# Input projection: gate slots first, waits per 128 tokens, values copied out of PSUM by ScalarE

## The diff under test

In all blocks but the last the order of the slots becomes 4, 5 (z), 0, 1, 2, 3 (xBC, dt), 6, 7 (v), 8 to 11 (q, k); the last block keeps its order. Buffers, loads and waits go by the position `p` in that order; convolution tiles, squares of x and loads of x keep their positions. In a block that begins with a gate slot TensorE waits for the low half of each token tile just ahead of that tile's group (`h_lo_done` is now four semaphores). The copies of v go from VectorE to ScalarE. `load_conv` waits for the stored tile that it reads, where it waited once for all. At the start the first gate slot is loaded ahead of the x tiles 1 to 3, and its high and low parts are made right after the first tile's; the odd transposes of block 0 use banks 2 and 3. One more block is written out in place of a turn of the loop.

```diff
@@ -81,7 +81,9 @@
-    USE = {4: 2, 6: 3, 8: 4, 10: 5}
+    USE = {6: 3, 8: 4, 10: 5}
+    Z_FIRST = (4, 5, 0, 1, 2, 3, 6, 7, 8, 9, 10, 11)
+    XBC_FIRST = tuple(range(SLOTS))
@@ -182,26 +184,46 @@
-        def wait_slot_used(eng, tb, s):
...
-            if s % 2 == 0 and s not in (2, 4):
-                eng.wait_ge(half_done, tb * 4 + (s - 4) // 2 if s >= 6 else tb * 4)
-            elif s in (2, 4):
-                eng.wait_ge(acc_ready[1], tb * USES + s // 2)
+        def is_last(tb):
+            return isinstance(tb, int) and tb == NTB - 1
...
+        def plan(tb):
...
+            return XBC_FIRST if is_last(tb) else Z_FIRST
...
+        def kind_at(tb, p):
...
+            return plan(tb)[p] if p < SLOTS else plan(tb + 1 if isinstance(tb, int) else 0)[p - SLOTS]
...
+        def z_use(tb):
+            return 2 if is_last(tb) else 0
...
+        def xbc_use(tb, ft):
+            return ft // 4 + (0 if is_last(tb) else 1)
...
+        def wait_slot_used(eng, tb, p):
...
+            if p % 2:
+                eng.wait_ge(acc_ready[3], tb * USES + p // 2)
+            elif p == 0:
+                eng.wait_ge(half_done, tb * 4)
+            elif plan(tb)[p - 2] < 4:
+                eng.wait_ge(acc_ready[1], tb * USES + p // 2)
...
-                eng.wait_ge(acc_ready[3], tb * USES + s // 2)
+                eng.wait_ge(half_done, tb * 4 + sum(k >= 4 and k % 2 == 0 for k in plan(tb)[:p - 1]))
...
-            with eng.Fori(1, NTB - 1) as tb:
+            with eng.Fori(1, NTB - 2) as tb:
...
+            body(NTB - 2, True, True)
...
-                return acc[:, 0:2].rearrange("p b (k c) -> p (b k) c", c=P)
+                return acc[:, 2:4].rearrange("p b (k c) -> p (b k) c", c=P)
@@ -247,12 +269,12 @@
-                if j == 0:
+                if not is_last(tb):
...
-                    if not isinstance(tb, int) or tb < NTB - 1:
-                        for u in range(TT):
-                            sp.wait_ge(ev_stored[u], 16 * ((tb + 1) * USES + 2))
-                    sp.wait_ge(halo_stored, 16 * 3)
+                    behind = tb + 1 if isinstance(tb, int) else 0
+                    sp.wait_ge(ev_stored[j % TT], 16 * ((tb + 1) * USES + xbc_use(behind, j) + 1))
+                    if j == 0:
+                        sp.wait_ge(halo_stored, 16 * 3)
@@ -260,16 +282,16 @@
+            load_slot(0, 0)
...
-            load_slot(0, 0)
...
-                    sp.wait_ge(ev_ready[u], tb * USES + USE[s - 1] + 1)
+                    sp.wait_ge(ev_ready[u], tb * USES + (z_use(tb) if s == 5 else USE[s - 1]) + 1)
@@ -393,12 +416,12 @@
-                for s in range(SLOTS):
-                    if s + 1 < SLOTS or more:
-                        split_slot(tb, s + 1)
+                for p, s in enumerate(plan(tb)):
+                    if p + 1 < SLOTS or more:
+                        split_slot(tb, p + 1)
...
-                            u, w = ft % 4, tb * USES + ft // 4
+                            u, w = ft % 4, tb * USES + xbc_use(tb, ft)
@@ -406,19 +429,25 @@
-                    if s > 0:
-                        for tile in convs(tb, s - 1, conv):
+                    if p > 0:
+                        for tile in convs(tb, p - 1, conv):
...
-                    for tile in convs(tb, s, conv):
+                    for tile in convs(tb, p, conv):
...
-                            w = tb * USES + USE[4]
+                            w = tb * USES + z_use(tb)
...
-                    if 4 <= s < 8 and more:
-                        x_squares(tb + 1, s - 4)
+                    if s == 7:
+                        for u in range(TT):
+                            w = tb * USES + USE[6]
+                            act.wait_ge(acc_ready[u], w + 1)
+                            act.wait_ge(ev_stored[u], 16 * w)
+                            act.copy(ev[:, u], acc[:, u]).then_inc(ev_ready[u], 1)
+                    if 4 <= p < 8 and more:
+                        x_squares(tb + 1, p - 4)
@@ -440,22 +469,21 @@
-            for u in range(TT - 1):
+            first_rstd(0)
+            split_slot(0, 0)
+            h_high(0, 0)
+            for u in range(1, TT):
...
-            h_high(0, 0)
-            first_rstd(TT - 1)
-            h_high(0, 1)
-            split_slot(0, 0)
-            h_high(0, 2)
-            h_high(0, 3)
+            for u in range(1, TT):
+                h_high(0, u)
...
-            def split_slot(tb, s):
-                par, n = s % 2, tb * (SLOTS // 2) + s // 2
+            def split_slot(tb, p):
+                par, n = p % 2, tb * (SLOTS // 2) + p // 2
@@ -512,16 +540,10 @@
-                for s in range(SLOTS):
-                    if s + 1 < SLOTS or more:
-                        split_slot(tb, s + 1)
-                    taps(convs(tb, s, conv))
-                    if s == 7:
-                        for u in range(TT):
-                            w = tb * USES + USE[6]
-                            dve.wait_ge(acc_ready[u], w + 1)
-                            dve.wait_ge(ev_stored[u], 16 * w)
-                            dve.tensor_copy(ev[:, u], acc[:, u]).then_inc(ev_ready[u], 1)
+                for p, s in enumerate(plan(tb)):
+                    if p + 1 < SLOTS or more:
+                        split_slot(tb, p + 1)
+                    taps(convs(tb, p, conv))
@@ -544,16 +566,16 @@
-            scale_x(0, 1)
...
+            split_slot(0, 0)
+            scale_x(0, 1)
...
+            gain_h(0, 2)
...
-            gain_h(0, 2)
...
-            split_slot(0, 0)
@@ -663,17 +685,19 @@
-                pe.wait_ge(h_lo_done, TT * (tb + 1))
-                for s in range(SLOTS):
-                    par = s % 2
-                    pe.wait_ge(slot_lo_done[par], tb * (SLOTS // 2) + s // 2 + 1)
+                if is_last(tb):
+                    for u in range(TT):
+                        pe.wait_ge(h_lo_done[u], tb + 1)
+                for p, s in enumerate(plan(tb)):
+                    par = p % 2
+                    pe.wait_ge(slot_lo_done[par], tb * (SLOTS // 2) + p // 2 + 1)
...
-                            pe.wait_ge(ev_ready[u], tb * USES + ft // 4)
+                            pe.wait_ge(ev_ready[u], tb * USES + xbc_use(tb, ft))
@@ -691,8 +715,12 @@
+                            if p == 0:
+                                pe.wait_ge(h_lo_done[u], tb + 1)
+                                if isinstance(tb, int) and tb == 0 and u == 2:
+                                    pe.wait_ge(h_f_done, TT)
...
-                                pe.wait_ge(ev_ready[u], tb * USES + USE[s])
+                                pe.wait_ge(ev_ready[u], tb * USES + (z_use(tb) if s == 4 else USE[s]))
```

More of the change, by code:

```diff
@@ L176, in in_proj_phase @@
         h_hi_done = sem("h_hi_done")
-        h_lo_done = sem("h_lo_done")
+        h_lo_done = some("h_lo_done", TT)
         cx_loaded = some("cx_loaded", CB)
@@ L230, in load_x, with load_slot @@
                 sp.dma_start(x_t[:, u:u + 1], x_src[:, bass.ds(tb * TT + u, 1), :]).then_inc(x_loaded[u], 16)
-            def load_slot(tb, s):
-                par, n = s % 2, tb * (SLOTS // 2) + s // 2
+            def load_slot(tb, p):
+                par, n = p % 2, tb * (SLOTS // 2) + p // 2
                 sp.wait_ge(slot_lo_done[par], n)
-                s = s % SLOTS
+                s = kind_at(tb, p)
                 if s < 4:
@@ L278, in store_conv, with store @@
                 sp.dma_start(xcT[j * P:(j + 1) * P, bass.ds(tb * TB, TB)], co[:, b]).then_inc(co_stored[b], 16)
-            def store(tb, s, conv):
+            def store(tb, p):
+                s = kind_at(tb, p)
                 if s < 4:
                     for ft in (2 * s, 2 * s + 1):
-                        u, w = ft % 4, tb * USES + ft // 4
+                        u, w = ft % 4, tb * USES + xbc_use(tb, ft)
                         sp.wait_ge(ev_ready[u], w + 1)
@@ L295, in token_block @@
             def token_block(tb, more, conv):
-                for s in range(SLOTS):
-                    if s + 2 < SLOTS or more:
-                        load_slot(tb, s + 2)
-                    if s > 0:
-                        store(tb, s - 1, conv)
+                for p in range(SLOTS):
+                    if p + 2 < SLOTS or more:
+                        load_slot(tb, p + 2)
+                    if p > 0:
+                        store(tb, p - 1)
                     elif conv:
-                        store(tb - 1, SLOTS - 1, True)
-                    if s == 2 and more:
+                        store(tb - 1, SLOTS - 1)
+                    if p == 2 and more:
                         for u in range(TT):
                             load_x(tb + 1, u)
-                    for tile in (convs(tb, s, conv) if s == 4 else []) + (convs(tb, s + 1, conv) if s >= 4 else []):
+                    for tile in (convs(tb, p, conv) if p == 4 else []) + (convs(tb, p + 1, conv) if p >= 4 else []):
                         load_conv(*tile)
-                    if s > 0:
```

(19 more changed lines are left out.)

## The computation

```python
h = rmsnorm(x, norm1_w)
proj = h @ w_in                      # 1024 -> 1536 + 512 + 1024 + 16 columns
q, k, v, z, xBC, dt_f, dt_b = jnp.split(proj, splits, axis=-1)
q = rmsnorm(q, q_norm_w) * (ATT_HEAD_DIM ** -0.5)
k = rmsnorm(k, k_norm_w)
...
xBC = jax.nn.silu(depthwise_conv(xBC, conv_w, conv_b))   # 5 taps, centred, over time
... * jax.nn.silu(z)
```

## Where the time went without the edit

| | |
|---|---|
| median of 3 runs | 3302.18 us (3299.89 to 3318.07) |
| the profiled execution | 3307.12 us, its span 3305.2 us |
| busy over the span | PE 93%, DVE 58%, ACT 42%, POOL 19% |
| mean granted clock of TensorE | 0.965 of full speed |
| first matmul of a slot | 26.70 us |
| last matmul of the input projection | ends at 757.5 us |
| first matmul of the attention stage | 771.17 us |

### Profiler output for the unedited kernel

How to read it: one execution, slowest core, us unless ns; L and a number is a source line. 1 busy time by engine, 2 the same in 40 slices (tenths; PEclk the granted TensorE clock), 3 DMA queues, 4 the chain that set the end, 5 groups by cost and what they waited for, 6 DMA issues and landing times. The chain is left out here.

```text
span 3305.2 us, 47188 instructions
## 1 busy us (share of the span) xinstructions
PE 3087.6 (93%) x15816; PEld 2664.1 (81%) x15816; DVE 1931.2 (58%) x2836; ACT 1387.1 (42%) x2636; POOL 618.2 (19%) x589
## 2 busy tenths in 40 slices
PE   7999999997899688889969999999999998999999
PEld 6877877786889556568858888999999997887887
DVE  3446556475667557744465555766676665455655
ACT  3343434355678356722243223433343333334443
POOL 5455535411111256612200000000000000000000
PEclk9999999998999788989989999999999999999999
DMA  8686959667764222266664444755575556667775
GB/s 275 239 296 242 334 175 338 223 242 147 142 128 89 71 78 83 73 209 217 192 232 150 145 140 144 229 172 174 173 242 177 171 167 225 223 213 237 271 250 209
DMA packets 495251, 639.59 MB, mean 194 GB/s; under 512 B 169776, under 2 KB 295136, under 8 KB 490784
## 3 DMA queue, kind: packets, MB, share of 16 engines
q1 hardware_dynamic: 466192, 531.44, 52.0%
q0 software_dynamic: 23728, 100.80, 8.5%
q10 hardware_dynamic: 5200, 5.70, 0.6%
HBM read 460.62 MB, written 177.75 MB: 193 GB/s over the span
## 5 line engine op out<-in xcount | busy, mean ns | idle before, releaser
L65 PE MATMUL u_acc<-u_h_hi,u_w_hi 128*128 128x384 f32 (+1 forms) x1848 | 653.5, 354 | 23.8 <-DVE u_h_lo L2465 20.7
L66 PE MATMUL u_acc<-u_h_lo,u_w_hi 128*128 128x384 f32 (+1 forms) x1848 | 652.8, 353 | 0.0
L67 PE MATMUL u_acc<-u_h_hi,u_w_lo 128*128 128x384 f32 (+1 forms) x1848 | 652.6, 353 | 0.0
L65 PEld LDWEIGHTS u_acc<-u_h_hi,u_w_hi 128*128 128x128 f32 x1848 | 347.8, 188 | 50.1 <-DVE u_w_lo L2453 22.0
L67 PEld LDWEIGHTS u_acc<-u_h_hi,u_w_lo 128*128 128x128 f32 x1848 | 347.9, 188 | 24.7
L66 PEld LDWEIGHTS u_acc<-u_h_lo,u_w_hi 128*128 128x128 f32 x1848 | 348.0, 188 | 24.0
L2709 ACT CAST d_hi<-d_raw 128x896 fp32r<-128x896 f32 (+1 forms) x231 | 224.2, 979 | 279.9 <-DMA d_raw<-hid_ops 146.1
L2730 DVE TENSOR_TENSOR d_lo<-d_raw,d_hi 128x896 fp32r<-128x896 f32 (+1 forms) x231 | 252.0, 1132 | 114.2 <-ACT d_hi L2709 108.6
L460 DVE TENSOR_TENSOR i_w_lo<-i_raw,i_w_hi 128x2048 fp32r<-128x2048 f32 x60 | 155.1, 2585 | 279.7 <-ACT i_w_hi L332 279.7
L65 PE MATMUL d_acc<-d_hi 128*128 128x512 f32 x770 | 301.9, 392 | 17.1 <-DVE d_lo L2730 12.9
L66 PE MATMUL d_acc<-d_lo,d_hi 128*128 128x512 f32 x770 | 301.7, 392 | 0.0
(11 more groups left out here) (264 smaller groups left out, 5832.4 us busy)
## 6 DMA issues: line engine op xcount, KB each, us to landing
u_w_lo<-w_ops SPq DMA_DIRECT2D x264, 256.0 KB, 3.0
i_raw<-w_in_dram SPq DMA_DIRECT2D x60, 1024.0 KB, 6.9
u_w_raw<-w_ffn_dram SPq DMA_DIRECT2D x198, 256.0 KB, 3.2
d_raw<-wd_ops SPq DMA_DIRECT2D x132, 256.0 KB, 5.3
d_raw<-hid_ops SPq DMA_DIRECT2D x154, 192.0 KB, 6.2
d_raw<-w_down_dram SPq DMA_DIRECT2D x99, 256.0 KB, 5.6
i_ops<-w_ffn_dram POOLq DMA_DIRECT2D x44, 512.0 KB, 6.7
w_ops<-i_ops POOLq DMA_DIRECT2D x22, 1024.0 KB, 7.0
```

Source lines behind the costliest of these rows:

```text
L65: pe.matmul(out, w_hi, x_hi, start=first, stop=False, skip_group_check=resumed)
L66: pe.matmul(out, w_hi, x_lo, start=False, stop=False, skip_group_check=resumed)
L67: return pe.matmul(out, w_lo, x_hi, start=False, stop=last, skip_group_check=resumed)
```

## Forecast, written ahead of the run

TensorE was taken as the bound, at 93% of the span, with waits in the input projection. Block changes 11.9 + values 15.0 + start 3.2 - new wait 9.9 = 20.2 us, from 3302.18 to 3282, range 3268 to 3294.

## On the chip

Change in run time: -1.1%.

The changed kernel takes 3268.73 us (median of 14 runs, 3252.57 to 3290.79) against 3312.69 before (14 runs, 3292.02 to 3328.03): ratio 0.9891, 95% interval 0.9868 to 0.9913, or 36 us (29 to 44) faster; the two medians lie 44 us apart, at the edge of that interval. The forecast was 20 us. The profiled execution took 3271.27 us (span 3269.5), 35.9 less than that of before.

What follows compares the result with a forecast made beforehand.

Steps and rivals of the forecast that it cites:

- Block changes: TensorE's waits for `h_lo` between token blocks: three of four cost nothing afterwards, 11.9 us gained; the last block's stays.
- Values on ScalarE: Copies of v out of PSUM, late in VectorE's order, come in time on ScalarE: 15.0 us gained.
- The cover: ScalarE's work behind the copies: cast ready 4 us into a 10.86 us slot, transposes due at its end; costs nothing.
- The new wait: Slot 7's low half, behind convolution tiles 2 and 3, which wait for dt and meet POOL's burst: 9.9 us lost.
- rival 2: Slot 7's low half late by the full 20.9 us over three blocks, start gains nothing: gain 6.0, 3296; chance 0.18.
- The start: Gate weights loaded ahead of three x tiles: first matmul at 23.5 instead of 26.70, 3.2 us gained.
- SyncE's queue: Waits for stored xBC tiles before reading them back, next slots' weights behind: costs nothing, some 2 us per block otherwise.
- The sum: 11.9 + 15.0 + 3.2 - 9.9 = 20.2 us gained in the input projection, 3282 for the kernel.
- rival 1: Slot 7's low half is never late: gain 30.1 us, 3272; chance 0.18.

Runs made afterwards that it cites:

- the stage of before alone: Kernel before with all behind the input projection left out, output filled with x by five DMAs: 805.5 us (6 runs).
- the stage's run of 771.93: One profiled run of the changed kernel's input projection alone, all later stages left out; median there 777.94 us (5 runs).
- the stage's two profiles: Profiled runs of the changed kernel's input projection alone: 791.75 us (waits in three blocks) and 771.93 us (no wait for `i_w_lo`).
- the later start: Changed kernel with eight dependent ScalarE copies at the input projection's end, delaying what follows: 3278.41 us (12 runs), ratio 0.9928.
- values back: Changed kernel with the copies of v put back on VectorE: 3295.21 us (12 runs), ratio 0.9988.
- the stage's own runs: Input projection alone: before 805.5, changed 777.94 us; on another chip changed 782.77, with SiLU and first tap ahead of the dt wait 771.75 us.
- x first: Changed kernel with SiLU and first tap ahead of the dt wait, and x tiles 1 to 3 loaded ahead of slot 0: 3262.46 us, ratio 0.9891.
- values alone: Kernel before with only the copies of v moved from VectorE to ScalarE: 3283.78 us (12 runs), ratio 0.994.
- pair before dt: Changed kernel with ScalarE's SiLU and first tap ahead of its wait for dt in the last xBC slot: 3259.36 us (6 runs), ratio 0.9863.
- POOL writing: Changed kernel with POOL's four operations per operand tile replaced by memsets, which read nothing: 3258.63 us, ratio 0.9869.
- the stage with the pair before dt: Input projection alone of the changed kernel with SiLU and first tap ahead of the dt wait: 771.75 us (5 runs).

## Afterwards

### Why the prediction came out as it did

*Block changes*: right. Three of four are gone, with the 11.9 us.

*Values on ScalarE*: right in place and size, 14.9 us in the profile of that part alone (1.3 us of it from the start, which scatters: the ninth matmul came at 28.70 instead of 30.02, with nothing changed there). The cover held: no wait for the copies, the casts or the transposes. The size came from one execution, though. In the profile of the stage of before alone (805.05 us, next to the median) these four waits take 15.6 us instead of 13.1, and TensorE's last product begins at 762.15 instead of 757.15.

*The new wait*: right in place, cause and start, wrong in how bursts and pair meet. The prediction placed the bursts at a fixed distance from the block's start, 68.5, 72.5 and 71.8 us, so that each would be running when the pair begins, and hold it by what is left of it: 0.5, 4.5 and 3.8 us. In the profiled execution they begin 76.7, 78.7 and 79.3 us after the block's start, 3.0, 4.4 and 5.2 us after the pair, and each holds it all the same, for 4.1 to 5.0 of its 5.5 us: 21.0 us lost, the bound of rival 2, against 9.9. So it was not the one that began first that went on, and it had not been in the rows of before either: there the pair that took 10.21 us began at 386.27, 0.16 us ahead of the burst (386.43), and was held. The meeting that the prediction had in mind exists too: in block 1 of the stage's run of 771.93 the end of a burst holds the pair for 0.7 us, and no wait follows. Whether a burst falls there changes from execution to execution. Of the three blocks it did so in three here, in three and none in the stage's two profiles, in two with the later start, and in two with the values back. By the stage's own runs the cost is 8 to 11 us. That 9.9 lies there is luck, since the positions that it was worked out from did not hold.

*The start*: wrong in the way, right in the size. The prediction put one microsecond on ScalarE's queue; it was more:

```profile
12.82 1.90 ACT L355 CAST i_w_hi<-i_raw 128x2048 fp32r<-128x2048 f32 x1 [6.45 <-DMA i_raw<-w_in_dram]
14.63 1.04 ACT L386 CAST i_h_hi<-i_h_f 128x1024 fp32r<-128x1024 f32 x1
15.57 1.05 ACT L376 ACTIVATE i_junk<-i_x_t 128x1024 f32<-128x1024 f32 x1
```

ScalarE stood for 6.45 us until the gate weights had landed, cast them and the first tile, and began the second x tile's squares at 15.57 without a pause (12.11 before). The x tiles also landed later (11.9 us after their issue, by the median of four, against 8.0); the start with x first turned both round, so which of the two weighs more is not shown. The first matmul came at 25.06, not 23.5, 1.6 us earlier than before instead of 3.2. That difference is no larger than the scatter of the start: with the same code there it was 25.80 and 25.12 in the stage of before and with the values alone, and 23.4 to 25.1 in the other profiles of the changed start. But TensorE now comes from the transposes without a rest and runs its first products 0.23 us apart, where before, after 6.92 us of rest, it ran them 0.43 us apart. Its ninth matmul starts at 27.00 instead of 30.02:

```profile
30.02 0.39 PE L67 MATMUL i_acc<-i_h_hi,i_w_lo 128*128 128x512 f32 x1
```

```profile
27.00 0.40 PE L67 MATMUL i_acc<-i_w_hi,i_h_lo 128*128 128x512 f32 x1
```

So the start gained 3.0 us, and block 0 ends 3.4 us earlier (164.60 against 168.02): the forecast size, by a term that the forecast did not have.

*Not foreseen*: the last block's wait for POOL, 1.9 us and 3.7 with the clock. It is there, at 1.1 us, with the values alone as well, and not with the values back: once TensorE is no longer held by the values there, q's scaling is next.

*SyncE's queue*: nothing, as forecast.

*The sum*: 20.2 us forecast for the stage, 28 in its own runs, 36 (29 to 44) for the kernel. The median of 3268.73 lies at the very edge of the range forecast (3268 to 3294), and it does so from a time before of 3312.69, 10 us above the 3302.18 that the forecast set out from: that it still lies inside is luck. The gain is nearer to rival 1's 30.1 than to 20.2. The profiles' 8.5 us in the stage are an execution with all three waits. What separates 20 from 28 is in part the execution of before that the terms were read from (5 us, above); the rest is open. What separates 28 from 36 is within the scatter of the runs or lies in the scan's two speeds. The latter are not the change's as such: profiles of four variants with the change's order (pair before dt, POOL writing, x first, values back) show 207.7, 208.3, 199.1 and 204.0 us, like before's 204.6. Whether the change alters how often each comes was not settled.

### What to carry to other kernels

Where TensorE waits for a PSUM copy that stands in a busy engine's queue behind other work, look for an engine whose copy of that tile is short and whose queue is free then; here that alone gave 20 us, and the reordering without it nothing that showed. When slots are permuted, follow each side chain that stays at its position, and ask which producer it now stands behind: here the four lines of the dt copy, moved behind the pair's, took the new wait out. One profile of a wait that hangs on two free-running chains says where it is, not what it costs; time the stage by itself, and ask of its longest runs whether they are the wait.

### What the runs showed of the hardware

Which of VectorE and POOL gives way when both read SBUF is not settled by which began its work first. Above, one step of VectorE begun 0.37 us before POOL's first operation was held through three of them. In the stage with the pair before dt it went the other way: POOL's operation, begun amid VectorE's eight steps, stood for 5.91 us, those steps and the low half behind them untouched (VectorE, then POOL):

```profile
382.30 5.39 DVE L520 SCALAR_TENSOR_TENSOR i_cy<-i_cx,i_cols,i_cy 128x512 f32<-128x512 f32 x8
387.60 2.29 DVE L488 TENSOR_TENSOR i_w_lo<-i_raw,i_w_hi 128x2048 fp32r<-128x2048 f32 x1
...
385.13 5.91 POOL L626 TENSOR_TENSOR i_ops<-i_ops 128x512 f32<-128x512 f32 x1
```

In both, the one that gets through keeps on through several instructions back to back, and the other waits. What ends such a series is not shown: in the first case it was a pause of 0.09 us, in the second, where POOL's 1.3 us must begin near 389.7, VectorE's records have no pause. The same section of the Trainium skill says that the order of issue decides who blocks; by the recorded starts, which are rough on POOL, the first case went against it.

The second is the scan: the same second half in 204 to 208 us at a mean granted clock of 0.83 to 0.85, or in 185 to 186 us at 0.94. With x first it has both: the first 56 us at 1.00, the next 60 at 0.86, 199.1 us in all. What tips it is open. The twelve runs with the later start fall into 3259 to 3267 and 3278 to 3292, as two speeds of that size would have it; this is argued, not shown.
